# Splitting two weight units per operation instead of one, in all projections of a decoder step

**Profile.** The page is one execution under the profiler, slowest core; times in us unless marked ns, Lnnn a source line. Parts: engine busy times, 40 slices in busy tenths (PEclk is TensorE's granted clock), DMA queues, the critical chain, the costliest instruction groups (busy, mean ns, idle before and its releaser), DMA issues.

```text
span 3029.8 us, 69084 instructions
## 1 busy us (share of the span) xinstructions
PE 2821.7 (93%) x22723; PEld 2665.9 (88%) x22723; DVE 2104.1 (69%) x5846; ACT 1452.0 (48%) x2767; POOL 144.6 (5%) x277
## 2 busy tenths in 40 slices
PE   7888984888999999999999999998799999999997
PEld 7788872555999999999999988897799999999997
DVE  4799997777667777567566766566566677657656
ACT  5333322333567655445455545454457755445444
POOL 0111111221000000000000000000000000000000
PEclk9899995888999999999999999999899999999999
DMA  6599984988555555555556555565355555555554
GB/s 217 200 332 333 336 290 147 334 310 307 185 177 180 185 181 182 180 181 181 187 164 222 201 190 207 206 224 184 134 171 177 186 185 181 181 180 180 186 168 137
DMA packets 181582, 627.90 MB, mean 207 GB/s; under 512 B 19536, under 2 KB 40416, under 8 KB 177104
## 3 DMA queue, kind: packets, MB, share of 16 engines
q1 hardware_dynamic: 135056, 449.74, 44.2%
q0 software_dynamic: 37920, 138.97, 13.0%
q10 hardware_dynamic: 8480, 37.59, 3.4%
HBM read 597.50 MB, written 28.73 MB: 207 GB/s over the span
## 4 chain that ended last, share of the span: by engine, by line
PE 73%; DVE 20%; issue 3%; ACT 2%; DMA 2%; DVEq 0%; ACTq 0%; POOLq 0%; POOL 0%; SPq 0%
PE stream L478 22%; PE stream L479 22%; PE stream L480 22%; DVE kring L1280 7%; DVE wlo L1157 5%; PE stream L552 1%; DMA vring<-in_cache_v 1%; PE mix L601 1%; PE mix L699 1%; DVE ze L1198 1%; PE mix L706 1%; PE mix L666 0%; DVE rows L1396 0%; DVE r L1494 0%; ACT whi L831 0%
## 5 line engine op out<-in xcount | busy, mean ns | idle before, releaser
L831 ACT ACTIVATE whi<-raw 128x512 fp32r<-128x512 f32 (+1 forms) x1696 | 1015.8, 620 | 1000.3 <-PE stream L480 805.2
L1157 DVE TENSOR_TENSOR wlo<-raw,whi 128x512 fp32r<-128x512 f32 (+1 forms) x1696 | 1098.1, 679 | 529.1 <-ACT whi L831 515.4
L478 PE MATMUL stream<-hA_hi,whi 128*128 128x264 f32 x2688 | 785.9, 292 | 72.4 <-DVE ze L1198 38.9
L478 PE MATMUL stream<-hB_hi,whi 128*128 128x264 f32 x2816 | 800.2, 284 | 2.5 <-DVE ab L1218 2.5
L479 PE MATMUL stream<-hB_lo,whi 128*128 128x264 f32 x2816 | 798.4, 284 | 0.0
L480 PE MATMUL stream<-hB_hi,wlo 128*128 128x264 f32 x2816 | 798.0, 283 | 0.0
L479 PE MATMUL stream<-hA_lo,whi 128*128 128x264 f32 x2688 | 772.7, 287 | 0.0
L480 PE MATMUL stream<-hA_hi,wlo 128*128 128x264 f32 x2688 | 771.9, 287 | 0.0
L478 PEld LDWEIGHTS stream<-hA_hi,whi 128*128 128x128 f32 x2688 | 517.4, 193 | 99.9 <-DVE wlo L1157 54.8
L478 PEld LDWEIGHTS stream<-hB_hi,whi 128*128 128x128 f32 x2816 | 531.0, 189 | 3.0 <-DVE wlo L1157 2.9
L479 PEld LDWEIGHTS stream<-hB_lo,whi 128*128 128x128 f32 x2816 | 531.4, 189 | 0.1
(11 more groups left out here) (302 smaller groups left out, 2544.0 us busy)
## 6 DMA issues: line engine op xcount, KB each, us to landing
raw<-in_w_f_in SPq DMA_DIRECT2D x352, 512.0 KB, 3.2
kring<-in_cache_k POOLq DMA_DIRECT2D x128, 512.0 KB, 5.3
raw<-in_w_f_o SPq DMA_DIRECT2D x128, 512.0 KB, 3.2
raw<-in_w_odd_in SPq DMA_DIRECT2D x128, 512.0 KB, 3.9
raw<-in_w_even_in SPq DMA_DIRECT2D x112, 512.0 KB, 6.1
vring<-in_cache_v POOLq DMA_DIRECT2D x92, 512.0 KB, 6.2
raw<-in_w_f_o SPq DMA_DIRECT2D x64, 384.0 KB, 3.5
v_spare<-in_cache_v POOLq DMA_DIRECT2D x36, 512.0 KB, 6.5
```

The costliest lines, as they stand in the source:

```text
L478: mm(bank, hi, p.src[0][:, kt, :], start=first, stop=False)
L831: A(whi[:, 4 * j + k, 0:n], raw[:, 4 * j + k, 0:n], ACT.Copy).then_inc(hi_done, 1)
L1157: v.tensor_tensor(wlo[:, 4 * j + k, 0:n], raw[:, 4 * j + k, 0:n], whi[:, 4 * j + k, 0:n].bitcast(F32), ALU.subtract).then_inc(lo_done, 1)
```

**Starting point.**

- median time: 3026.6 us
- profiled execution, its own time: 3031.39 us
- its span in the trace: 3029.8 us
- PE (TensorE) busy: 2821.7 us, 93%
- DVE (VectorE) busy: 2104.1 us, 69%
- ACT (ScalarE) busy: 1452.0 us, 48%
- all `whi` copies on ACT: 1696, mean 620 ns
- all `wlo` subtractions on DVE: 1696, mean 679 ns
- 200 to 300 us (first projection): DVE busy 99.86 of 100 us, PE 88.03, ACT 36.84; DMA share 0.94
- 1000 to 1300 us (feed-forward): PE busy 300.00 of 300 us, DVE 202.88, ACT 153.59; DMA share 0.55
- 1800 to 2100 us (odd projection): PE busy 288.39 of 300 us, DVE 194.15, ACT 150.07; DMA share 0.59

**Task.**

```python
z = h @ w_in                       # layer 0: 2048 x 7168
y = concat(hgrn2(z), moba(z)) @ w_out
x = x + y; x = x + conv_ffn(rms_norm(x), ...)      # 2048 x 11264, 5632 x 2048
z = rms_norm(x) @ w_in             # layer 1: 2048 x 8192
q, k = rope(q), rope(k)
y = (layer_norm(retention(q, k, v)) * silu(g)) @ w_out
x = x + y; x = x + conv_ffn(rms_norm(x), ...)
```

**Patch.** Each of the two helpers now handles two neighbouring units (1024 columns) in one operation, so a tile takes two copies and two subtractions instead of four. A copy waits until both of the units whose places it takes are used, a subtraction until both copies are counted. The counts rise by two at once; TensorE's waits stay as they were, one per unit.

```diff
             def hi_tile(p, i, j):
 
-                for k in range(4):
-                    if k % 2 == 0:
-                        act.wait_ge(raw_landed[2 * j + k // 2], 16 * i + 16 * (p.u0 // 8 + 1))
+                for k in (0, 2):
+                    act.wait_ge(raw_landed[2 * j + k // 2], 16 * i + 16 * (p.u0 // 8 + 1))
                     if not (isinstance(i, int) and p.u0 + 8 * i == 0):
-                        act.wait_ge(unit_used, 8 * i + (p.u0 + 4 * j + k + 1 - SLOTS))
-                    n = p.ktu * P
-                    A(whi[:, 4 * j + k, 0:n], raw[:, 4 * j + k, 0:n], ACT.Copy).then_inc(hi_done, 1)
+                        act.wait_ge(unit_used, 8 * i + (p.u0 + 4 * j + k + 2 - SLOTS))
+                    n, two = p.ktu * P, slice(4 * j + k, 4 * j + k + 2)
+                    A(whi[:, two, 0:n], raw[:, two, 0:n], ACT.Copy).then_inc(hi_done, 2)
...
             def lo_tile(p, i, j):
 
-                for k in range(4):
-                    dve.wait_ge(hi_done, 8 * i + (p.u0 + 4 * j + k + 1))
-                    n = p.ktu * P
-                    v.tensor_tensor(wlo[:, 4 * j + k, 0:n], raw[:, 4 * j + k, 0:n], whi[:, 4 * j + k, 0:n].bitcast(F32),
-                                    ALU.subtract).then_inc(lo_done, 1)
+                for k in (0, 2):
+                    dve.wait_ge(hi_done, 8 * i + (p.u0 + 4 * j + k + 2))
+                    n, two = p.ktu * P, slice(4 * j + k, 4 * j + k + 2)
+                    v.tensor_tensor(wlo[:, two, 0:n], raw[:, two, 0:n], whi[:, two, 0:n].bitcast(F32), ALU.subtract)\
+                        .then_inc(lo_done, 2)
```

**Effect.** The kernel needs nearly the same time, 0.22% more.

With two units per operation the kernel takes 3035.06 us (median of 16 runs, 3030.04 to 3039.26) against 3027.63 us before (16 runs, 3023.37 to 3035.82): a ratio of 1.0022, 95% interval 1.0013 to 1.0031. It is slower by 7 us, inside the range that was given. Single executions of one kernel lie up to 15 us apart, so a span of one trace says little here. The profiled executions have spans of 3029.8 us before and 3033.9 us after.

The account below looks back on a forecast made before the run. VectorE was taken to set the pace while key pages are scored, and TensorE to wait for VectorE and ScalarE in the odd projection: 3026.6 - 6 + 10 + 1 = 3031.6 us; predicted 3031 us, 3020 to 3041.

Parts of the forecast that it names:

- Six microseconds are won while VectorE scores key pages: First projection, VectorE busy without a gap: two operations fewer in each of 46 tiles, 0.14 us per tile, save 6 us.
- Before the retention scores TensorE waits about 1 us longer in 7 heads, 7 us: Odd projection: the later evacuation lengthens TensorE's 8.9 us wait for VectorE's rotation by about 1 us in 7 heads, 7 us.
- For the copy of the sample outputs it waits 0.45 us longer in 7 heads, 3 us: Odd projection: TensorE's 4.1 us wait for ScalarE's copy grows by about 0.45 us in 7 heads, 3 us.
- Phase starts add 1 us: At two phase starts the first unit arrives later, which may add 1 us.
- Elsewhere a tile of 5.7 us hides the delay: In most stages TensorE has another 5.7 us tile to hide an evacuation that comes 1 us later.
- The DMA might swallow the gain: First projection: early DMA, 94% busy, swallows the 6 us; with 2 us chain delays about 3040 us; slower by over 0.3%: 0.28.

**Why the prediction was right.**

It said 3031 us in a range of 3020 to 3041 us, in essence no change with a lean to slower: 6 us won in the first projection, 10 us lost in the odd one, 1 us at the starts of phases. Measured were 3035.06 us against 3027.63 us, 7 us slower, an interval of 4 to 9 us. The mechanisms were right; the terms were off by 1 to 2 us each, partly in opposite directions, so that the sum came so close is partly luck. The main cause is the odd projection: there VectorE evacuates a finished tile only after it has split the units that replace the tile's last ones, and with two units per operation this split ends 1.0 us later (2.31 instead of 1.30 us after TensorE's last use). In that projection TensorE's waits grew by 7.9 us and the stage by 8.3 us. With pairs there alone the kernel takes 3037.67 us, 0.35% more than before.

- *Six microseconds are won while VectorE scores key pages.* Right, a little less: the stretch is 338.6 us long instead of 343.9 us, 5.3 us, and the whole kernel takes 3023.0 us with pairs in the first projection alone (0.9986 of before, 4 us less). It rests on a fixed 0.07 us per operation, which a tile's split of 2.35 us instead of 2.50 us confirms. The Trainium skill, in "Vector Engine (DVE) Microarchitecture Reference", section "Measured stream behaviour on trn2", gives about 75 ns per instruction after queue overlap; the trace agrees with its 0.07 us.
- *Before the retention scores TensorE waits about 1 us longer in 7 heads, 7 us.* The mechanism was right, the size a little too large: the wait went from 8.9 to 14.5 us, 5.6 us more, that is 0.8 us in each of seven heads.
- *For the copy of the sample outputs it waits 0.45 us longer in 7 heads, 3 us.* Right: from 4.1 to 7.5 us. With only the subtractions in pairs this wait is 4.4 us, so the growth comes from ScalarE's longer copy.
- *What was not foreseen in that stage:* a third wait, for the last operation of the previous head, grew from 4.8 to 7.3 us; on the other side TensorE's stalls on its own issue fell from 10.3 to 4.1 us, of which 2.6 us came back as a wait for a subtraction. The stage is 8.3 us longer in all, where 10 us had been summed.
- *Phase starts add 1 us.* Too small: in the two traces the first page score comes 1.1 us later (108.1 to 109.2 us) and the even output projection starts 1.9 us later; and over all traces the first page score comes at 108.7 to 111.9 us with pairs in the first projection and at 105.6 to 108.1 us without. With pairs in everything but the two input projections the kernel takes 3029.73 us, 0.06% more than before, an interval of -0.04% to 0.16%.
- *Elsewhere a tile of 5.7 us hides the delay.* Right: in 300 us of the feed-forward TensorE is busy for 300 us before and after, though VectorE has 13 us and ScalarE 20 us less to do there.
- *The DMA might swallow the gain.* It did not: it moved 338 instead of 331 GB/s there, and with four units per subtraction the scored stretch even went to 334.9 us.

The decisive test of the cause took the long operations off the path and left them as long as they are: with the whole change, but the rotation ahead of the tile's last split and the sample outputs' copy ahead of the last weight copy, the kernel takes 3017.22 us, 18 us less than the change, and the two waits fall from 14.5 and 7.5 us to 5.0 and 2.2 us. With the same two moves and single units in that projection its stage is just as long, 468.8 against 468.5 us. So neither the longer operations nor the release of two places at a time cost by themselves there; what costs is what stands behind them in program order. The parts measured alone, pairs in the first projection, in the odd one and in all others, are -4, +11 and +2 us and come to 8 us for the 7 us of the whole. Open is why pairs of copies alone cost 16 us, of which the traces place 13 us, and whether the first pair of each tile outside the first projection costs 0 or 2 us.

**What to carry to other kernels.**

Merging two operations saves the fixed part of one, here 0.07 us on VectorE, and in this kernel that counted only where VectorE set the pace; where others wait for the last operation it adds the length of the second half, here 0.4 us on ScalarE (1.06 instead of 0.64 us) and 0.5 us on VectorE (1.23 instead of 0.69 us), one behind the other. The Trainium skill says it both ways in "Perfetto Trace Analysis", section "Optimizing Scalar/DVE Operations": larger operations if the engine is saturated, and where it is not but causes bubbles on other engines, "breaking up instructions may allow work to be completed sooner"; the traces here show both in one kernel, so the choice is made by stage. Better than the choice of a size was the order: with what TensorE waits for ahead of the bulk work the kernel takes 3017 us with pairs everywhere and also with pairs in the first projection alone, and 3013.56 us, 0.9949 of before, with the sizes chosen by stage.

**What was not expected of the hardware.**

In the odd projection TensorE twice stands still for 4.9 and 5.4 us before the change, and the profile shows nothing that it waits for. Between the two stalls lie exactly 768 matmuls of the projection, before and after the change: 16 tiles of 48, one turn of the engine's loop over two heads. So they stand where that loop jumps back. The short loops of the feed-forward, two tiles a turn, show nothing of the kind: TensorE is busy for 300 of 300 us there. No instruction of TensorE was changed, yet the second stall is 2.6 us after the change, when the profile puts it down to a subtraction. It is 2.2 to 3.6 us in the four kernels with all of the odd projection's copies in pairs, also in the one with the two moves, whose other waits are short (2.4 us), and 4.1 to 5.4 us in the ten others. So the shorter stall goes with the paired copies and not with longer waits elsewhere, and it hides a part of their cost. Why such a turn costs about 5 us, and why paired copies shorten it, was not settled.
